# Two raw weight buffers in turn, squares written to tiles of their own, and another order of the first loads

## The edit

The raw chunks alternate between two buffers, `stage0` and `stage1`, so the load of chunk c waits for the split of chunk c-2. The squares are dumped into a tile of their own (`squares` in the first part, `merged2` and later `ptc` in the second), four rows of it in turn, so `wq` no longer waits for the product buffer; its last two chunks wait for the last attention product, and one addition of GpSimd waits for the squares that use `merged2`. Chunk 0 is loaded in two transfers of four rows in place of four of two. SyncE's first loads come in another order. The lists of the compute engines stay as they are. Small tiles are packed into shared ones, and a parameter of the builder is set; both make room for the second buffer.

```diff
 FIRST_ORDER = {
     "SYNC": """
-        pos:0 xl:0 wl:0,0 wl:0,1 gin:0 wl:0,2 wl:0,3 cst:0 xl:1 xl:2 xl:3 al:0 xl:4 xl:5 wl:1,0 wl:1,1 wl:1,2 xl:6
-        wl:1,3 xl:7 dt:5 xl:8 up:0 xl:9 wl:2,0 ...
+        gin:0 xl:0 kl:0 kl:1 xl:1 xl:2 xl:3 xl:4 pos:0 al:0 wl:1,0 wl:1,1 wl:1,2 wl:1,3 xl:5 xl:6 cst:0
+        xl:7 dt:5 xl:8 up:0 xl:9 wl:2,0 ...
...
-        stage = sb("stage", [P, KT * 512])
+        stage = [sb(f"stage{i}", [P, KT * 512]) for i in range(2)]
...
-        s_raw = [sem("chunk_loaded_first"), sem("chunk_loaded_last")]
+        s_raw = [[sem(f"chunk_loaded_{half}_{i}") for half in ("first", "last")] for i in range(2)]
...
-            place = proj[NB - 1] if c == C_KB else stage
+            place = proj[NB - 1] if c == C_KB else stage[c % 2]
...
+        def load_keys(sp, half):
+            k = slice(half * KT // 2, (half + 1) * KT // 2)
+            sp.dma_start(raw(C_KB)[:, k], w_keys[:, k]).then_inc(s_raw[0][half], 16)
         def load_chunk(sp, c, quarter):
-            if c > C_KVQ:
-                split_done(sp, c - 1)
-            elif c == C_KVQ:
-                sp.wait_ge(s_wsq, quarter // 2 + 1)
-                sp.wait_ge(s_wsq0, quarter // 2 + 1)
+            if c > 2:
+                split_done(sp, c - 2)
+            elif c == 2:
+                sp.wait_ge(s_raw[0][quarter // 2], 16)
             k = slice(2 * quarter, 2 * quarter + 2)
-            src = w_keys if c == C_KB else w_chunks[c - 1]
-            sp.dma_start(raw(c)[:, k], src[:, k]).then_inc(s_raw[quarter // 2], 16)
+            sp.dma_start(raw(c)[:, k], w_chunks[c - 1][:, k]).then_inc(s_raw[c % 2][quarter // 2], 16)
+        def chunk_loaded(eng, c, half):
+            eng.wait_ge(s_raw[c % 2][half], 32 * (c // 2) + (16 if c % 2 == 0 else 32))
-        def chunk_squares(act, c, dump, half):
+        def chunk_squares(act, c, half, dump):
             if c == 0 and half == 0:
                 act.wait_ge(s_gin, 16)
-            act.wait_ge(s_raw[half], 32 * (c + 1))
+            chunk_loaded(act, c, half)
+            need(act, s_wsq, 2 * c + half)
             first, rows = half * KT // 2, KT // 4 if c == 0 else KT // 2
             for k in range(first, first + rows):
-                last = act.activation(dump[k], raw(c)[:, k, :], ACT.Square,
+                last = act.activation(dump[k % 4], raw(c)[:, k, :], ACT.Square,
                                       scale=gains(c)[:, k:k + 1], accum_out=wsq[:, c, k:k + 1])
...
+            squares = sa("squares", [P, 4, 512], F16)
...
                     if kind == "wq":
-                        target_free(act, n)
-                        chunk_squares(act, n, [weights(n)[:, 1, k, :] for k in range(KT)], key[2])
+                        chunk_squares(act, n, key[2], [squares[:, k, 0:WIDTH[n]] for k in range(4)])
...
+            squares_early = merged2[:, :].bitcast(F16)
+            squares_late = ptc[:, :, :, :].rearrange("p a h k -> p (a h k)")
...
+                        if u == 2:
+                            pool.wait_ge(s_wsq, 2 * C_WO0)
                         pool.tensor_tensor(mg[u][:, j * 512:(j + 1) * 512], gtmp[i % 2][:, :], tb[i % 2][:, :],
                                            ALU.add).then_inc(s_mg, 1)
...
                     if kind == "wq":
-                        if n > C_GB0:
-                            target_free2(act, n)
-                            chunk_squares(act, n, [weights2(n)[:, 1, k, :] for k in range(KT)], key[2])
-                        else:
-                            chunk_squares(act, n, [o16[k // 4][:, k // 2 % 2, k % 2 * 512:(k % 2 + 1) * 512]
-                                                   for k in range(KT)], key[2])
+                        if n >= C_WO0:
+                            act.wait_ge(s_pvo, NB)
+                        place = squares_late if n >= C_WO0 else squares_early
+                        chunk_squares(act, n, key[2], [place[:, k * 512:(k + 1) * 512] for k in range(4)])
...
-    nc = bacc.Bacc("TRN2", target_bir_lowering=False, num_devices=NCORES)
+    nc = bacc.Bacc("TRN2", target_bir_lowering=False, num_devices=NCORES, dynamic_dma_scratch_size=256)
```

More of the change, by code:

```diff
@@ L132 @@
     "SYNC": """
-        pos:0 xl:0 wl:0,0 wl:0,1 gin:0 wl:0,2 wl:0,3 cst:0 xl:1 xl:2 xl:3 al:0 xl:4 xl:5 wl:1,0 wl:1,1 wl:1,2 xl:6
-        wl:1,3 xl:7 dt:5 xl:8 up:0 xl:9 wl:2,0 wl:2,1 dt:6 wl:2,2 wl:2,3 dt:7 xl:11 xl:10 dt:8 xl:12 dt:9 xl:13 wl:3,0
+        gin:0 xl:0 kl:0 kl:1 xl:1 xl:2 xl:3 xl:4 pos:0 al:0 wl:1,0 wl:1,1 wl:1,2 wl:1,3 xl:5 xl:6 cst:0
+        xl:7 dt:5 xl:8 up:0 xl:9 wl:2,0 wl:2,1 dt:6 wl:2,2 wl:2,3 dt:7 xl:11 xl:10 dt:8 xl:12 dt:9 xl:13 wl:3,0
         xl:14 wl:3,1 xl:15 dt:10 wl:3,2 wl:3,3 xl:16 dt:11 xl:17 dt:12 wl:4,0 dt:13 wl:4,1 wl:4,2 xl:18 dt:14 xl:19
@@ L400, in first_chunk_squares @@
                 dve.wait_ge(s_gsq, 1)
-            dve.wait_ge(s_raw[half], 32)
+            chunk_loaded(dve, C_KB, half)
             for k in range(half * KT // 2 + KT // 4, (half + 1) * KT // 2):
@@ L580, in _ @@
                         sp.dma_start(gain_in[:, :], g_in).then_inc(s_gin, 16)
-                    if kind == "wl":
+                    if kind == "kl":
+                        load_keys(sp, n)
+                    elif kind == "wl":
                         load_chunk(sp, n, key[2])
@@ L994, in hybrid_block @@
             og = sa("og", [P, BH, BV])
-            mtop, mrow, msc, minv, sscale = [sa(nm, [P, n]) for nm, n in (
-                ("mtop", 4), ("mrow", 2), ("msc", 2), ("minv", 2), ("sscale", 2))]
+            few = sa("few", [P, 20])
+            mtop, mrow, msc, minv, sscale, omax, oinv, opow, tick = [few[:, a:b] for a, b in (
+                (0, 4), (4, 6), (6, 8), (8, 10), (10, 12), (12, 14), (14, 16), (16, 18), (18, 20))]
             mx, mm, nm, dsk, es, rsum, den, rden = [sa(nm_, [P, HEADS]) for nm_ in (
                 "mx", "mm", "nm", "dsk", "es", "rsum", "den", "rden")]
[L999 to L1003, removed]
+            per_head = sa("per_head", [P, 6, BH])
+            ss4, var4, ln4, y4, nt4, r4 = [per_head[:, i, :] for i in range(6)]
             ysc = sa("ysc", [P, 2, NB, 2])
```

## The computation

```python
def hybrid_layer(x, positions, g_in, w_in, ...):
    h = rms_norm(x, g_in)
    proj = h @ w_in                    # 1024 -> 4880: qa ka va za | qb kb vb zb a_lr | gate_a gate_b
    oa = sliding_window_gqa_sinks(rope(qa), rope(ka), va, attn_sinks) * silu(za)
    ya = oa @ w_out_a
    log_a = log_sigmoid(a_lr @ w_alpha_up + b_alpha) / 16
    ob = gla_chunked(qb, kb, vb, log_a)             # linear attention: a state that runs over all rows
    ob = rms_norm_per_head(ob) * g_gla_norm * silu(zb)
    yb = ob @ w_out_b
    merged = sigmoid(gate_a) * ya + sigmoid(gate_b) * yb
    return x + merged @ w_o
# reference: rms_norm(hybrid_layer(x, ...), g_final)
```

## Where the time went without the edit

| what | value |
|---|---|
| time, median of 3 (lowest, highest) | 585.2 us (585.17, 585.77) |
| span of the profiled execution, slowest core (core 7) | 584.8 us |
| spans of the eight cores | 578.6 to 584.8 us |
| PE busy | 530.9 us, 91% |
| DVE busy | 387.2 us, 66% |
| ACT busy | 379.2 us, 65% |
| ACT idle ahead of squares until a load of `stage` landed | 13.7 us in 6 waits |
| bytes moved, 0 to 10 us and 10 to 20 us | 156 and 268 GB/s |
| the gain vector's load (4 KB), issued at 2.67 us | 7.6 us from issue to landing |
| PE busy in 0:10, 10:20, 20:30, 30:40, 40:60, 60:100 us | 0.00, 2.98, 7.48, 8.09, 17.08, 38.44 us |
| PE busy in 100:200, 200:300 us | 100.00, 99.41 us |
| PE busy in 500:515, 515:520, 520:545 us | 12.84, 3.26, 24.35 us |
| granted PE clock in those three (1 is full) | 1.00, 0.68, 0.93 |

### One profiled run, no edit

The page is one execution under the profiler, slowest core; times in us unless marked ns, Lnnn a source line. Parts: engine busy times, 40 slices in busy tenths (PEclk is TensorE's granted clock), DMA queues, the critical chain, the costliest instruction groups (busy, mean ns, idle before and its releaser), DMA issues. The chain is left out here.

```text
span 584.8 us, 9690 instructions; the slowest of 8 cores (578.6 to 584.8 us)
## 1 busy us (share of the span) xinstructions
PE 530.9 (91%) x3253; PEld 305.1 (52%) x3253; DVE 387.2 (66%) x1000; ACT 379.2 (65%) x922; POOL 138.4 (24%) x231
## 2 busy tenths in 40 slices
PE   1488999999999999999999998999998798979895
PEld 1365556565555656665655464554654545434442
DVE  3788555455366466754483458698887899787653
ACT  4887865743763856769823547677987769665533
POOL 2000303331122335445466300102010030311200
PEclk9999999999999999999999999999997989979998
DMA  6825986815666574997134000504052053407002
GB/s 167 272 73 142 222 180 164 190 45 108 181 143 147 142 136 99 169 199 191 37 73 145 1 1 2 143 2 145 2 155 61 1 168 87 143 1 249 4 37 108
DMA packets 77405, 66.30 MB, mean 113 GB/s; under 512 B 64838, under 2 KB 64940, under 8 KB 77356
## 3 DMA queue, kind: packets, MB, share of 16 engines
q1 hardware_dynamic: 77356, 65.69, 43.6%
HBM read 47.81 MB, written 2.10 MB: 85 GB/s over the span
## 5 line engine op out<-in xcount | busy, mean ns | idle before, releaser
L459 PE MATMUL bank<-wbuf,hTo 128*128 128x512 f16 x1152 | 259.1, 383 | 4.3 <-DVE wbuf L449 1.6
L459 PEld LDWEIGHTS bank<-wbuf,hTo 128*128 128x128 f16 x1152 | 112.9, 99 | 139.4 <-issue 9.9
L822 PE MATMUL bank<-x,kw 128*128 128x512 f16 x336 | 79.2, 379 | 0.4 <-POOL kw L673 0.4
L459 PE MATMUL bank<-wkey,hTr 128*128 128x272 f16 x648 | 79.5, 279 | 0.0
L449 DVE SCALAR_TENSOR_TENSOR wbuf<-stage,wgi,wbuf 128x512 f16<-128x512 f32 x96 | 69.4, 767 | 6.9 <-ACT wbuf L437 3.3
L459 PEld LDWEIGHTS bank<-wkey,hTr 128*128 128x128 f16 x648 | 62.7, 98 | 13.8 <-DMA hTr<-x 0.3
L915 DVE SCALAR_TENSOR_TENSOR x<-xin,rstd,x 128x1024 f16<-128x1024 f32 x32 | 42.2, 1320 | 20.5 <-ACT x L701 20.0
L391 ACT ACTIVATE wbuf<-stage,gain_in 128x512 f16<-128x512 f32 x64 | 45.3, 710 | 7.4 <-DMA stage<-w_chunks 7.3
L437 ACT ACTIVATE wbuf<-stage,wgi 128x512 f16<-128x512 f32 x62 | 41.1, 712 | 13.6 <-DVE wgi L422 7.7
L822 PEld LDWEIGHTS bank<-x,kw 128*128 128x128 f16 x336 | 32.1, 98 | 33.5 <-POOL kw L673 1.9
L701 ACT ACTIVATE x<-xin,rstd 128x1024 f16<-128x1024 f32 x32 | 36.5, 1142 | 16.5 <-PE bank L822 13.8
(11 more groups left out here) (296 smaller groups left out, 855.7 us busy)
## 6 DMA issues: line engine op xcount, KB each, us to landing
stage<-w_chunks SPq DMA_DIRECT2D x52, 512.0 KB, 6.9
xin<-x_blocks SPq DMA_DIRECT2D x32, 512.0 KB, 4.9
sg<-x_own SPq DMA_DIRECT2D x4, 512.0 KB, 6.5
out<-o SPq DMA_DIRECT2D x4, 512.0 KB, 2.6
proj<-w_keys SPq DMA_DIRECT2D x4, 272.0 KB, 6.9
brn<-g_final SPq DMA_DIRECT2D x1, 512.0 KB, 10.0
hTr<-x SPq DMA_TRANSPOSE x27, 5.1
up<-kw SPq DMA_DIRECT2D x3, 8.5 KB
```

Source lines behind the costliest of these rows:

```text
L459: last = pe.matmul(o, lhs[:, l, k0 + k, :], rhs[:, r, k0 + k, cols], start=k == n == 0, stop=k == kn - 1 and n == 2)
L822: last = pe.matmul(bank[4 + 2 * p + half][:, :], kw16[n % 2][:, l, p * P:(p + 1) * P], xs[:, r, half * 512:(half + 1) * 512], start=n == i ...
```

## A guess before measuring

TensorE was taken to bound the kernel from about 60 us on, the chain of load, ScalarE and VectorE before. +1.8 - 1.5 - 2.5 - 1.1 = -3.3 gave 581.9 us, range 577.5 to 586.0, 8 times in 10.

## Timing with the edit

Slower: a run takes 0.69% more time than it did.

| | before | after |
|---|---|---|
| time | 585.17 us (584.91 to 585.77) | 588.28 and 590.76 us |
| ratio to before, 95% interval | | 1.0069 (1.0042 to 1.0097) |
| spans of cores at a mean granted clock over 0.975, median | 580.75 us (222 spans, from the executions beside the experiments) | 584.9 us (32 spans) |
| TensorE sums chunk 1's squares, mean of eight cores | 43.7 us | 48.2 us |
| TensorE sums chunk 6's squares, mean of eight cores | 279.2 us | 283.4 us |

The kernel became slower by 0.7%, about 4 us.

The account below looks back on a forecast made before the run.

Parts of the forecast that it names:

- When the positions land: At the start: positions loaded behind 3.7 MB land at an estimated 17 us, 18 at measured rates, delaying VectorE by 3.6 us.
- What the delay costs at the start: At the start: VectorE's 3.6 us delay, less 1.3 us slack of the first split as block 1 comes early: net +2.3.
- Some of it absorbed by 60 us: Before TensorE bounds the kernel at 60 us: some 0.5 of the +2.3 us is absorbed, leaving +1.8.
- The middle, -1.5 us: Raw chunk loads no longer wait for the previous split; TensorE's three waits for squares, 2.9 us, mostly vanish: -1.5.
- Late, -2.5 and -1.1 us: Chunk 12: TensorE's 2.5 us wait for squares goes (-2.5); half of 2.25 us lost to TensorE's lower clock returns (-1.1).
- The way to the other side: Positions land at 19 us or later, nothing absorbed, +4.5; late work waits for VectorE's merging, gives 2: 587.7 us; slower 0.16.

## Looking back

### Why the prediction was wrong

**The outcome and its cause.** The forecast was 581.9 us, a gain of 3.3; the kernel took 588.3 and 590.8 us against 585.2. The cause is the place of one small load. The positions (2.5 KB) were issued behind the gains, the keys and five blocks of x, 3.7 MB, and VectorE's list reads them ahead of the turned block and the first chunk's scale, on which the first product hangs. VectorE stood idle for them 4.5 to 5.7 us on the eight cores. With the positions issued first in the changed kernel the spans of the cores fell from 584.9 to 579.6 us in the median; with the old kernel's positions put behind the same 3.7 MB they rose from 580.75 to 585.35.

**When the positions land: right in mechanism, 0.9 us too early.** The forecast took 17 us. VectorE read them at 17.1 to 18.7 us on the eight cores, 17.9 in the mean; the 18 us that the measured rates alone had given was nearer. The Trainium skill says on the page "DMA: Bandwidth & Descriptors", in "Queues, rings and completion order", that on each SDMA engine descriptors are consumed in ring order and that a transfer's semaphore increment lands only after every earlier write of that engine. The traces agree: the same 2.5 KB took 1.8 us from issue to landing when issued first (the changed kernel with the positions first, core 1) and 12.2 us behind 3.7 MB (the changed kernel, core 1).

**What the delay costs at the start: the step that failed.** The forecast took 3.6 us for VectorE's delay and gave 1.3 back, because on the slowest core ScalarE had waited 2.57 us for block 1 and the first split had stood 1.3 us behind a scale that was ready: +2.3. On that core the slack was indeed used up, and the split came 3.3 us later. But it was the only core of eight that had any: on the others the first split had begun right behind the scale, on core 1 after waiting 1.32 us for it. So in the mean of eight cores VectorE read the positions 4.7 us later (17.9 against 13.2), the first split came 4.5 us later and chunk 1's squares were summed 4.5 us later, not 2.3. About half of the miss is VectorE's longer delay (4.7 for 3.6 us), the other half the slack that seven cores did not have.

**Some of it absorbed by 60 us: wrong.** Half a microsecond was forecast. With only the order of loads changed, the delay was 4.3 us at chunk 1 and 4.3 at chunk 6, at 280 us: TensorE is busy here almost without a gap, and nothing gave the late start back.

**The middle, -1.5 us: too large.** The wait of 2.9 us for squares before was again that of the slowest core; it was 2.0 on core 0 and 1.5 on the other six. After the change it was 1.5 on all eight. What went was the part that a load had caused; what stayed is ScalarE's own work. With the two buffers and the old order of loads, chunk 6 was reached at about the same time as before (279.3 against 279.2 us), and from there to chunk 11 it took 207.7 us against 208.1, in the mean of eight cores; in the changed kernel it took 207.2. So the middle gave 0.4 to 0.9 us.

**Late, -2.5 and -1.1 us: the load's wait went, most of the gain did not come.** The load of chunk 12 does start earlier and ScalarE no longer waits 5.0 us for it on core 7. But ScalarE's list does the squares in two halves with steps between them that need VectorE's scales, and these were ready only at 509.3 us there. The load had hidden that wait. TensorE's wait shrank from 2.5 to 1.5 us on core 7, from 2.3 to 1.5 on core 0, and stayed 1.5 on cores 1 and 6. With the two buffers and the old order of loads, the stretch from chunk 11's sum to chunk 12's took 24.6 us against 25.2 in the mean of eight cores, a gain of 0.6 where 2.5 had been forecast. The clock came back in full on core 7 (12.61 to 10.52 us for 48 products), but 1.4 us of the 2.1 became a wait for VectorE's low part, and from chunk 12's sum to chunk 13's the core gained only 28.7 - 28.2 = 0.5 us; on cores 0, 1 and 6 this stretch took 28.2 us before as well as after. With the squares in one piece the wait for them went to nothing and the time did not fall (583.7 us against 583.4), nor did this place get shorter on the two cores that kept the full clock (18.4 us from the products ahead of the squares to those of the next chunk, with the squares in one piece or in two). So once the load's wait is gone the late stretch is bound by VectorE's chain of scales and parts, not by the load or the squares.

**The sum.** Measured by parts: about +4.6 us of span for the order of loads, about -1 for the buffers, +3.6; the changed kernel's spans were +4.15 us, and the 0.5 between them stays untraced. The way to the other side that the forecast named had the positions at 19 us or later, nothing absorbed and the late gain held by VectorE. The last two are what happened, and the positions came halfway to it, at 17.9. It was given too small a chance, 0.16, because the 1.3 us of slack and the 1.5 us in the middle had been taken from the one core where they were largest, and because the late wait was counted as gone in full, though ScalarE had VectorE's scales to wait for next.

### What to carry to other kernels

Before a small load is moved behind large ones, find the first instruction that reads it and what stands behind that instruction in its engine's list: here 2.5 KB that only a table of angles needed held up the first product by 3.3 to 5.8 us. Read a slack or a wait on several cores before putting it in a sum: here the slack at the start stood on the slowest core alone, and its waits in the middle were nearly twice those of most others. When a load's wait is taken away, ask what its engine waits for next: a wait of 5.0 us for a load covered one of 3.8 us for another engine's result.

### What the runs showed of the hardware

One long wait can cost TensorE more than two short ones. With the positions first alone, waits of 1.45, 1.92 and 1.44 us stood around the turned block on core 7, and the 48 products took 10.52 us, at a granted clock of 1.00 (2.4 GHz) between 514 and 521 us; cores 2 to 6 showed the same 10.52. With the first wait removed and the second grown to 3.54 us they took 13.27 on core 7, at a mean granted clock of 0.56 in the same stretch, which is nearly all at the lower level of 1.2 GHz. TensorE's idle fell by 1.27 us (4.81 to 3.54) and its products took 2.75 us longer:
```profile
514.00:521.00 7.00, 6.73 (x32) 3.07 (x33) 5.82 (x11) 4.37 (x7) 0.00 (x0) 1.00 0.00 0
```
```profile
514.00:521.00 7.00, 6.51 (x18) 2.49 (x19) 5.83 (x10) 4.57 (x7) 0.00 (x0) 0.56 0.03 9
```
These are the stretch 514 to 521 us of core 7, with the positions first alone and with chunk 12's squares in one piece as well: length, busy time of PE, PEld, DVE, ACT and POOL, granted clock, DMA share, GB/s.

The length of the wait alone does not decide it. All eight cores had the 3.54 us; on six of them the 48 products took 12.2 to 13.3 us, and on cores 2 and 6 they took 10.52 at a granted clock of 1.00. In the kernel before, with the wait for the squares at 2.3 to 3.0 us on cores 0, 3, 5 and 7, the clock fell behind it on all four; on the other four cores it was 1.4 to 1.6 us and the clock stayed at full. What sets the two cores with 3.54 us and full clock apart is not shown.
